# Column halves in the opening, separate buffers for the two halves of the recurrence, and the position-bias products moved to two norm gaps

## The chip, the cores and the metric

The kernel runs on one core of a Trainium2 chip, in one launch. The metric is device time in microseconds: the median over runs of the whole program. One further execution of the kernel before was profiled, and its trace gives every time below; times in the trace count from the start of its span.

## The reference, cut to what matters

A two-layer trunk over 256 tokens with 1024 features, all in float32. Layer 0 is a recurrent block and a dense SwiGLU of 3072 units; layer 1 is sparse attention and a mixture of 8 experts (top 2, 3584 units each). After each layer comes a gated embedding, and every stage begins with an RMS norm. The change sits in layer 0 and in the tables for the attention's position bias:

```python
def recurrent_block(xn, w_in, conv_w, conv_b, w_a, b_a, w_x, b_x, lam, w_out):
    gate, xr = jnp.split(xn @ w_in, 2, axis=-1)
    xr = causal_dwconv(xr, conv_w, conv_b)             # 4 taps along the tokens
    r = sigmoid(block_diag_linear(xr, w_a, b_a))
    i = sigmoid(block_diag_linear(xr, w_x, b_x))
    log_a = -8.0 * r * softplus(-lam)
    a = exp(log_a)
    u = sqrt(-expm1(2.0 * log_a)) * (i * xr)
    h = scan(h_t = a_t * h_{t-1} + u_t)
    return (gelu(gate) * h) @ w_out

# attention: bias_c = tbl[rel_bucket(dist_c)] on the compressed scores,
# bias_s, bias_w = tbl[rel_bucket(distance)] on the other two branches
```

## The kernel before

**Numbers.** Every large product is made of three products of rounded float32 (`fp32r`): each operand is split into a high part and the rest, and high times high, high times rest and rest times high are summed. Weights come in chunks of 1 MB (128 partitions x 2048 floats). The SP queue loads chunk n into `raw[n % 7]`; ScalarE (ACT) copies it to `whi` (`split_hi`, L558, three slots); VectorE (DVE) subtracts to get `wlo` (`split_lo`, L946). A load waits until DVE has done the chunk seven places before (`lo_done`), `split_hi` waits until TensorE (PE) has used the chunk three places before (`pe_used`). `hi_to(n)` and `lo_to(n)` do all splits up to chunk n - 1, so the place of these calls in each engine's program is its schedule; all orders are written out by hand, with semaphores between the engines.

**Chunks.** `C_IN` = 0 to 7 are the input projection (first the half for xr, blocks 0 to 7 of 128 features, two in each chunk, then the half for the gate, blocks 8 to 15), `C_OUT` = 8 to 11 the output projection, `C_FFN` = 12 onward the dense block (for each of 12 steps two chunks of gate and up columns, and one of down rows), then the embedding, key and value weights (`C_KV`), attention, the router `C_RT`, and from `C_MOE` the experts. The last stage, the second embedding, reads `C_MOE` + 0 to 4 again as slots behind the experts.

**Opening.** SP issues the input `X` in two halves of 128 tokens, `raw[0]`, `raw[1]`, seven small loads of parameter rows, then `raw[2]` onward. ACT's queue loads the constants `sq` (identity and three tables, 256 KB) and then the norm's scale `gain` (512 KB). GpSimd (POOL) clears `bd`, then loads the four block-diagonal gate matrices, `relb` and the next norm's scale. `norm_stats` and `rows_of` make the scaled rows `xn`, `norm_T` transposes them on PE in quarters (t, h) of 128 tokens by 512 features, `xT_hi` and `xT_lo` split the result into `xTh` and `xTl`. ACT does `hi_to(1)`, then the four `xT_hi`; DVE `lo_to(1)`, then the four `xT_lo`; PE waits for all four.

**Recurrent block.** `w_in(n)` multiplies the two blocks of a chunk into bank blk % 4 of `ps` by `transposed_product` (24 matmuls of 256 columns, L1507 to L1509). `xr(m)` copies a block to `xrp`, `conv(m)` makes `xc` on DVE with four instructions (L1050, L1053), `gate_products(half)` multiplies four blocks by `bd` (L1588, four instructions for each). Between them DVE works out softplus of lambda from `prm` (`lsp`, L1027 to L1046), whose rows PE transposes after `w_in(0)`. For each half of four blocks ACT does the sigmoids (`gates_of`), `decay_of` (exp and tanh), `root_of` (sqrt) and four `gelu`; DVE does `recur(half)`: squares, the products with `i_`, the root's product, four scans, and the product with the gelu. Both halves use the same `r_`, `i_`, `a_`, `s_`, so `gates_of(1)` waits for `y_done` of half 0. `y_hi` and `y_lo` split the result; PE multiplies the first two output chunks once `yl_done` is 1, and the last two (`rows_pair`) once it is 2.

**Position bias.** After the last `w_in`, PE multiplies the bucket table `relb` with one-hot rows `hotv` into bank 4 (L1609, the bias by distance) and in 30 matmuls of 16 columns into bank 5 (L1614, the compressed bias). DVE copies them to `rev` and `cbias`; POOL then writes `rev` to DRAM, once for each of 128 partitions (`bias_by_distance`, 3 MB, L517), from where the attention's table `tt` is read much later. ACT waits for the end of that write before its splits in the dense block (`rev_out`).

**Gaps.** At each norm inside the kernel PE has little to do. `keep_warm(bank, count)` fills two of these gaps with products of the identity (L1489, two instructions for each count): 24 before the second half of `N_FFN0`, 24 before `N_KV`. The tail's gate chunks are split by DVE in the order chunk 3, `norm_stats(6, ...)`, chunk 4.

## Time and profile before

| | us |
|---|---|
| runs (median; lowest to highest of 3) | 1626.21; 1624.53 to 1629.04 |
| the profiled execution's own time | 1624.09 |
| its span in the trace | 1622.3 |
| PE busy, share of the span | 1546.1 (95%) |
| DVE busy | 1250.1 (77%) |
| ACT busy | 1045.8 (64%) |
| recurrent block's input products start | 21.9 |
| dense block's first product | 123.0 |

The span runs from the first to the last instruction on the core; 1.8 us of the own time lie around it. Matmuls overlap, so a busy PE is not PE at its peak: start times a step apart tell its rate. PEclk is the share of full speed (2.4 GHz) that TensorE's clock was granted; 0.50 is 1.2 GHz. A row "idle before <- X" says what ended the idle time ahead of an instruction.

### The profile page before, as it was taken

Reading aid. Unit: us, or ns where it says so; the run is one execution under the profiler, and the core shown is the slowest. Engines: PE = TensorE matmul, PEld = TensorE weight load, DVE = VectorE, ACT = ScalarE, POOL = GpSimd, SP = SyncE. Lnnn points to the kernel's source line nnn. Section 1 sums busy time; section 2 is a strip of 40 time slices with the busy share of each in tenths; the row PEclk is TensorE's granted clock in tenths of the full one; section 3 lists DMA queues with packets and bytes.
Section 4 is the critical chain, followed back from the end, with each engine's and each line's share of the span. In section 5 each row is a group of like instructions: output and inputs, shape, how many; then the busy total and the mean of one; then the engine's idle time right before and its main releaser. Section 6 shows DMA issues by size and latency. Waiting matters only on the chain.

```text
span 1622.3 us, 21723 instructions
## 1 busy us (share of the span) xinstructions
PE 1546.1 (95%) x8169; PEld 1307.8 (81%) x8169; DVE 1250.1 (77%) x1028; ACT 1045.8 (64%) x994; POOL 25.3 (2%) x36
## 2 busy tenths in 40 slices
PE   5999999999867889999999999999999999999996
PEld 5889999989767778888888888888888888888885
DVE  5775444568458578898898898888889889889894
ACT  4754434466356357777777786776777777777764
POOL 1000000000000000000000000000000000000000
PEclk8989999999889989999999999999999999999998
DMA  9559555546301359999999999999999999999960
GB/s 317 174 98 293 187 183 186 186 155 218 120 1 53 125 212 357 371 349 361 370 346 362 368 353 354 372 351 352 374 350 352 376 348 351 379 350 348 379 244 26
DMA packets 209230, 448.24 MB, mean 276 GB/s; under 512 B 9291, under 2 KB 53419, under 8 KB 209180
## 3 DMA queue, kind: packets, MB, share of 16 engines
q1 hardware_dynamic: 204780, 431.41, 74.8%
q0 software_dynamic: 4112, 15.34, 3.8%
q10 hardware_dynamic: 288, 0.79, 0.1%
q8 instruction: 36, 0.59, 0.1%
q14 instruction: 14, 0.11, 0.0%
HBM read 442.26 MB, written 5.24 MB: 276 GB/s over the span
## 4 chain that ended last, share of the span: by engine, by line
PE 89%; DVE 7%; ACT 2%; DMA 1%; issue 1%; DVEq 0%; SPq 0%; ACTq 0%
PE ps L1478 23%; PE ps L1480 23%; PE ps L1479 23%; PE ps L1507 4%; PE ps L1508 4%; PE ps L1509 4%; PE ps L1941 2%; DVE wlo L946 1%; PE ps L1489 1%; DMA raw<-in_rg_w_in_dram 1%; DVE Ssb L1268 1%; DVE nmx L1272 1%; PE ps L1614 1%; ACT Psb L838 1%; DVE xTl L993 1%
## 5 line engine op out<-in xcount | busy, mean ns | idle before, releaser
L946 DVE TENSOR_TENSOR wlo<-raw,whi 128x2048 fp32r<-128x2048 f32 x409 | 931.8, 2281 | 248.6 <-ACT whi L558 246.6
L558 ACT ACTIVATE whi<-raw 128x2048 fp32r<-128x2048 f32 x409 | 780.0, 1909 | 369.4 <-PE ps L1480 264.0
L1478 PE MATMUL ps<-whi,xeh 128*128 128x512 f32 x896 | 359.1, 401 | 1.6 <-DVE xel L1350 1.6
L1480 PE MATMUL ps<-whi,xel 128*128 128x512 f32 x896 | 354.3, 395 | 0.0
L1479 PE MATMUL ps<-wlo,xeh 128*128 128x512 f32 x896 | 353.9, 395 | 0.0
L1480 PEld LDWEIGHTS ps<-whi,xel 128*128 128x128 f32 x896 | 168.5, 188 | 40.8
L1478 PEld LDWEIGHTS ps<-whi,xeh 128*128 128x128 f32 x896 | 168.5, 188 | 39.5 <-issue 1.8
L1479 PEld LDWEIGHTS ps<-wlo,xeh 128*128 128x128 f32 x896 | 168.6, 188 | 38.0
L1507 PE MATMUL ps<-xTh,whi 128*128 128x256 f32 x608 | 174.0, 286 | 11.4 <-DVE xTl L993 11.1
L1478 PE MATMUL ps<-whi,hth 128*128 128x512 f32 x448 | 178.5, 398 | 0.0
L1480 PE MATMUL ps<-whi,htl 128*128 128x512 f32 x448 | 177.2, 395 | 0.0
L1479 PE MATMUL ps<-wlo,hth 128*128 128x512 f32 x448 | 177.0, 395 | 0.0
L1508 PE MATMUL ps<-xTl,whi 128*128 128x256 f32 x608 | 172.8, 284 | 0.0
L1509 PE MATMUL ps<-xTh,wlo 128*128 128x256 f32 x608 | 172.8, 284 | 0.0
L1507 PEld LDWEIGHTS ps<-xTh,whi 128*128 128x128 f32 x608 | 117.5, 193 | 13.0 <-DVE xTl L993 8.9
L1508 PEld LDWEIGHTS ps<-xTl,whi 128*128 128x128 f32 x608 | 117.5, 193 | 0.5
L1509 PEld LDWEIGHTS ps<-xTh,wlo 128*128 128x128 f32 x608 | 117.5, 193 | 0.0
L1480 PEld LDWEIGHTS ps<-whi,htl 128*128 128x128 f32 x448 | 84.2, 188 | 20.4
L1479 PEld LDWEIGHTS ps<-wlo,hth 128*128 128x128 f32 x448 | 84.2, 188 | 19.6
L1478 PEld LDWEIGHTS ps<-whi,hth 128*128 128x128 f32 x448 | 84.2, 188 | 19.6
L1478 PE MATMUL ps<-whi,xTh 128*128 128x512 f32 (+1 forms) x160 | 61.8, 386 | 5.8 <-DVE wlo L946 3.9
L1479 PE MATMUL ps<-wlo,xTh 128*128 128x512 f32 (+1 forms) x160 | 60.5, 378 | 0.0
(297 smaller groups left out, 1512.7 us busy)
## 6 DMA issues: line engine op xcount, KB each, us to landing
raw<-in_moe_w_gu_dram SPq DMA_DIRECT2D x224, 1024.0 KB, 5.1
raw<-in_moe_w_down_dram SPq DMA_DIRECT2D x112, 1024.0 KB, 5.1
raw<-in_ffn_w_gu_dram SPq DMA_DIRECT2D x24, 1024.0 KB, 5.2
raw<-in_ffn_w_down_dram SPq DMA_DIRECT2D x12, 1024.0 KB, 5.0
raw<-in_rg_w_in_dram SPq DMA_DIRECT2D x8, 1024.0 KB, 12.5
raw<-in_ple_w_gate_dram SPq DMA_DIRECT2D x8, 1024.0 KB, 5.0
raw<-in_rg_w_out_dram SPq DMA_DIRECT2D x4, 1024.0 KB, 11.0
raw<-in_nsa_w_q_dram SPq DMA_DIRECT2D x4, 1024.0 KB, 5.9
```

What stands on the lines that cost most here:

```text
L558: nc.scalar.activation(whi[:, n % SPL, 0:width], raw[:, n % RAW, 0:width], ACT.Copy)\
L838: last = nc.scalar.activation(Psb[:, n % 2, br, 0:w], Ssb[:, n % 2, br, 0:w], ACT.Exp, bias=nmx[:, n % 2, br:br + 1], accum_out=rs[:, b, b ...
L946: v.tensor_tensor(wlo[:, n % SPL, 0:width], raw[:, n % RAW, 0:width], whi[:, n % SPL, 0:width].bitcast(F32), ALU.subtract).then_inc(lo_don ...
L993: v.tensor_tensor(xTl[:, 4 * h:4 * h + 4, P * t:P * t + P], ps[:, bank(t, h), :].rearrange("p (b n) -> p b n", n=P), xTh[:, 4 * h:4 * h + ...
L1268: v.tensor_tensor(Ssb[:, n % 2, :, 0:w], ps[:, n % 2, :].rearrange("p (r s) -> p r s", r=2)[:, :, 0:w], bias, ALU.add).then_inc(S_done, 1)
L1478: mm(to, sh, mh_, start=start, stop=False)
L1479: mm(to, sh, ml_, start=False, stop=False)
L1480: return mm(to, sl, mh_, start=False, stop=stop)
L1507: mm(to, wh[:, k, cs], xTh[:, k, :], start=a, stop=False)
L1508: mm(to, wh[:, k, cs], xTl[:, k, :], start=False, stop=False)
L1509: last = mm(to, wl[:, k, cs], xTh[:, k, :], start=False, stop=z)
L1941: last = nc.tensor.transpose(ps[:, 4, P * f:P * f + P], hm[:, j % 2, P * f:P * f + P], ident)
```

## The change

It has five parts. **Opening:** the norm's scale is issued first on ACT's queue, then only the identity; the other constants follow later on the same queue. POOL's loads wait for `raw[0]`. Chunk 0 is split in two column halves with the quarters' splits between them, PE runs 16 `keep_warm` ahead of block 0 and starts block 0 on the first half. **Recurrent block:** the second half gets buffers of its own in `xrp` and `xn`; the sigmoids become tanh with half the scale and the factors folded into later instructions; gate products are spread between the blocks; blocks 8 to 15 get eight banks; ACT's and DVE's orders change. **Bias by distance** moves to the `N_FFN0` gap, with 12 `keep_warm` in place of 24, and `rev` is copied after that norm. **Compressed bias** (23 different products in place of 30) replaces the 24 `keep_warm` ahead of `N_KV`. **Small orders:** the router's copy ahead of a split, and chunk 4 of the tail split ahead of the norm statistics.

```diff
@@ buffers
+        rev = sb("rev", [H, 384])
...
+        r2, i2 = xrp[:, 4:8, 0:S], xrp[:, 0:4, 0:S]
+        a2, s2 = (xn[:, n, :].rearrange("p (b s) -> p b s", s=S) for n in range(2))
+        r_of, i_of = (r_[:, :, :], r2), (i_[:, :, :], i2)
+        a_of, s_of = (a_[:, :, :], a2), (s_[:, :, :], s2)
@@ GpSimd
             pool.wait_ge(bd_zero, 1)
+            pool.wait_ge(raw_in[0], 16)
@@ ScalarE
-            act.dma_start(sq[:, :, :], square).then_inc(sq_in, 16)
             act.dma_start(gain[:, 0, :], g_mix[0]...)
+            act.dma_start(sq[:, 0, :], square[:, 0, :]).then_inc(ident_in, 16)
...
-            hi_to(1)
-            for t, h in quarters:
-                xT_hi(N_MIX0, t, h)
+            xT_hi(N_MIX0, 0, 0)
+            xT_hi(N_MIX0, 0, 1)
+            column_half_hi(0)
+            xT_hi(N_MIX0, 1, 0)
+            xT_hi(N_MIX0, 1, 1)
+            column_half_hi(1)
+            act.dma_start(sq[:, 1:4, :], square[:, 1:4, :]).then_inc(sq_in, 16)
             hi_to(3)
...
             def gates_of(half):
-                if half:
-                    act.wait_ge(y_done, 1)
...
-                        nc.scalar.activation(dst[:, b % 4, :], ps[:, 4 + b % 4, at_:at_ + S], ACT.Sigmoid,
-                                             bias=prm[:, 8 * v + b:8 * v + b + 1]).then_inc(ri_ev, 1)
+                        nc.scalar.activation(dst[half][:, b % 4, :], ps[:, 4 + b % 4, S * w:S * w + S], ACT.Tanh,
+                                             bias=hb[:, w, b:b + 1], scale=0.5).then_inc(ri_ev, 1)
...
             decay_of(0)
             hi_to(8)
-            gelu(0)
-            gelu(1)
+            gates_of(1)
+            decay_of(1)
             root_of(0)
             hi_to(9)
-            gelu(2)
-            gelu(3)
-            gates_of(1)
-            decay_of(1)
+            root_of(1)
+            for m in range(4):
+                gelu(m)
+            hi_to(10)
...
             y_hi(0)
-            hi_to(10)
             for m in range(4, 8):
                 gelu(m)
-            root_of(1)
             hi_to(11)
             y_hi(1)
...
-            act.wait_ge(rev_out, 16)
@@ VectorE
-            lo_to(1)
-            for t, h in quarters:
-                xT_lo(N_MIX0, t, h)
+            xT_lo(N_MIX0, 0, 0)
+            xT_lo(N_MIX0, 0, 1)
+            column_half_lo(0)
+            xT_lo(N_MIX0, 1, 0)
+            xT_lo(N_MIX0, 1, 1)
+            column_half_lo(1)
             lo_to(3)
...
             lo_to(8)
-            recur(0)
-            recur(1)
+            decay_squares(0)
+            decay_squares(1)
+            inputs_of(0)
+            scan_of(0)
+            lo_to(9)
+            y_of(0)
+            inputs_of(1)
+            y_lo(0)
+            scan_of(1)
             lo_to(10)
+            y_of(1)
             y_lo(1)
             lo_to(11)
...
             block_norm(H_OUT, C_OUT + 3, N_FFN0, 2)
+            dve.wait_ge(setup_ps, 2)
+            v.tensor_copy(rev[:, :], ps[0:H, 0, 0:384]).then_inc(rev_done, 1)
...
             for t, h in quarters:
                 xT_lo(N_KV, t, h)
+            dve.wait_ge(setup_ps, 3)
+            for b in range(TB):
+                o = 8 * H * (1 - b)
+                link(v.tensor_copy(cbias[:, b, :, :], ps[:, 3, o:o + NC * H].rearrange("p (c h) -> p h c", c=NC)))
...
-            lo_to(C_MOE + 2)
+            lo_to(C_MOE + 1)
             dve.wait_ge(pe_used, C_RT + 1)
             v.tensor_copy(lgT[:, :], ps[0:E, 0, 0:S]).then_inc(lgT_done, 1)
+            lo_to(C_MOE + 2)
             dve.wait_ge(lg_ps, 1)
...
             split_lo(C_MOE + 3, shift=c1)
+            split_lo(C_MOE + 4, shift=c1)
             norm_stats(6, 0)
             norm_stats(6, 1)
-            split_lo(C_MOE + 4, shift=c1)
@@ TensorE
             for t, h in quarters:
                 norm_T(N_MIX0, t, h)
-            pe.wait_ge(xT_done, 4)
+            keep_warm(3, 16)
...
+            for blk in range(2, 6):
+                in_block(blk)
             pe.wait_ge(prm_done, 1)
+            gate_products((0, 1))
+            in_block(6)
+            gate_products((2, 3))
+            in_block(7)
+            in_block(8)
+            gate_products((4, 5))
+            in_block(9)
+            in_block(10)
+            gate_products((6, 7))
+            for blk in range(11, 16):
+                in_block(blk)
...
             rows_pair(C_OUT + 2, 4, low_banks, xTh, xTl, between=N_FFN0)
-            keep_warm(7, 24)
+            pe.wait_ge(x_upd, 1)
+            mm(ps[0:H, 0, :], relb[:, :], hotv[:, 0, :], start=True, stop=True).then_inc(setup_ps, 1)
+            keep_warm(7, 12)
...
-            pe.wait_ge(psg_done, 1)
-            keep_warm(0, 24)
+            pe.wait_ge(psg_done, 4)
+            compressed_bias(range(23)).then_inc(setup_ps, 1)
             for t, h in quarters:
                 norm_T(N_KV, t, h)
```

The halves are split by `column_half_hi(part)` and `column_half_lo(part)`, one instruction each on columns 128 x part to 128 x part + 127 of all eight row groups. `in_block(blk)` is `transposed_product` for one block, into bank blk % 4 below 8 and bank blk - 8 from there, waiting for all 16 gate evacuations (`ri_ev`) from block 12 on. `decay_squares` is the first three instructions of the former `recur`, `inputs_of` the root's product, `scan_of` the four scans, `y_of` the product with the gelu. PE also waits for `rev_done` ahead of the dense block's first down product and for `setup_ev` ahead of the second key chunk's value rows.

## Rows read from the trace of the kernel before

**Rows 1.** The page's chain of work that ended last, by engine.

```profile
PE 89%; DVE 7%; ACT 2%; DMA 1%; issue 1%; DVEq 0%; SPq 0%; ACTq 0%
```

**Rows 2.** The same chain in order of time, opening: start us, us, what.

```profile
1.65 13.54 DMA raw<-in_rg_w_in_dram
```

**Rows 3.** DMA queues of the first 40 us: packets, MB, engine share.

```profile
q0 software_dynamic: 368, 1.05, 9.3%
```

**Rows 4.** Busy us and count by stretch; last: PEclk, DMA share, GB/s.

```profile
15.00:21.90 6.90, 0.01 (x1) 0.01 (x1) 4.75 (x6) 5.66 (x6) 0.00 (x0) 0.58 1.11 335
21.90:26.40 4.50, 4.50 (x21) 4.50 (x22) 4.40 (x2) 3.19 (x2) 0.00 (x0) 0.50 1.10 347
26.40:36.00 9.60, 9.60 (x82) 9.60 (x82) 5.17 (x21) 2.70 (x5) 0.00 (x0) 1.00 1.11 347
```

**Rows 5.** Timelines of ACT and DVE, opening and convolutions: start us, us, instruction.

```profile
22.20 1.91 ACT L558 ACTIVATE whi<-raw 128x2048 fp32r<-128x2048 f32 x1 [1.33 <-DMA raw<-in_rg_w_in_dram]
...
30.01 0.26 DVE L1027 COPY prm<-ps 128x96 f32<-128x96 f32 x1 [3.58 <-PE ps L1594]
...
36.30 0.41 DVE L1050 TENSOR_SCALAR xc<-xrp,prm 128x256 f32<-128x256 f32 x1
...
50.58 1.52 DVE L1053 SCALAR_TENSOR_TENSOR xc<-xrp,prm,xc 128x256 f32<-128x256 f32 x3
```

**Rows 6.** Groups by line and form, to 123 us: xcount, busy us, mean ns.

```profile
L658 ACT ACT_TABLE_LOAD x3 | 3.8, 1283 | 0.1
L946 DVE TENSOR_TENSOR wlo<-raw,whi 128x2048 fp32r<-128x2048 f32 x13 | 29.7, 2288 | 9.9 <-ACT whi L558 9.8
L1078 DVE TENSOR_TENSOR_SCAN r_<-a_,i_ 128x256 f32<-128x256 f32 x8 | 4.9, 671 | 0.1
L1070 DVE TENSOR_TENSOR r_<-a_ 128x1024 f32<-128x1024 f32 x2 | 2.4, 1222 | 7.7 <-ACT s_ L649 7.7
```

**Rows 7.** The chain again, gate and setup products.

```profile
58.83 3.53 PE ps L1588 x16
...
80.58 9.37 PE ps L1614 x60
```

**Rows 8.** The stretches at the clock's fall and its return.

```profile
84.00:85.00 1.00, 1.00 (x9) 1.00 (x8) 0.97 (x2) 1.00 (x1) 0.00 (x0) 0.71 0.00 0
...
94.00:95.00 1.00, 1.00 (x5) 0.79 (x4) 0.97 (x2) 0.00 (x0) 0.00 (x0) 0.67 0.00 0
```

**Rows 9.** Timelines of PE, DVE, ACT, the `N_FFN0` gap and behind.

```profile
115.54 5.52 PE L1489 MATMUL ps<-sq 128*128 128x128 f32 x48
...
118.58 1.41 DVE L987 SCALAR_TENSOR_TENSOR xn<-X,rstd,gain 128x512 f32<-128x512 f32 x2
...
135.87 3.72 ACT L558 ACTIVATE whi<-raw 128x2048 fp32r<-128x2048 f32 x2 [9.65 <-DMA bias_by_distance<-rev]
```

**Rows 10.** DMA queues of 110 to 126 us, as in rows 3.

```profile
q0 software_dynamic: 350, 1.61, 95.4%
q1 hardware_dynamic: 122, 0.12, 2.2%
```

**Rows 11.** DMA issues of 103 to 106 us: KB, us to landing.

```profile
raw<-in_ffn_w_gu_dram SPq DMA_DIRECT2D x1, 1024.0 KB, 37.3
```

**Rows 12.** Timelines of ACT and PE in the `N_KV` gap.

```profile
358.68 0.69 ACT L735 ACTIVATE psg<-ps,rstd 128x512 f32<-128x512 f32 x1 [0.61 <-PE ps L1480]
...
363.84 1.91 PE L1496 MATMUL ps<-sq,xn 128*128 128x128 f32 x16
```

**Rows 13.** DVE's timeline at the router.

```profile
567.45 0.17 DVE L1311 COPY lg<-ps 128x16 f32<-128x16 f32 x1 [0.47 <-PE ps L1874]
```

**Rows 14.** Waits of 1580 to 1623 us: us in total, times, longest.

```profile
PE ps L1478 <- DVE wlo L946: 3.9, 1, 3.9
```

**Rows 15.** ACT's timeline in the tail.

```profile
1594.59 1.92 ACT L558 ACTIVATE whi<-raw 128x2048 fp32r<-128x2048 f32 x1 [4.80 <-PE ps L1480]
```

**Rows 16.** The stretch behind that wait, as in rows 4.

```profile
1604.00:1606.00 2.00, 2.00 (x5) 1.61 (x6) 0.00 (x0) 0.00 (x0) 0.00 (x0) 0.50 0.03 8
```

More of the change, by code:

```diff
@@ L133, in trunk @@
         spare = sb("spare", [P, 16])
+        rev = sb("rev", [H, 384])
         rg = ExitStack()
         par_rows = sb("par_rows", [96, P], where=rg)
-        hotv = sb("hotv", [NB + 1, 2, 512], where=rg)
-        relb = sb("relb", [NB + 1, H], where=rg)
-        rev = sb("rev", [H, 512], where=rg)
         bd = sb("bd", [P, 2, KD, P], where=rg)
@@ L149, in trunk @@
         lsp = sb("lsp", [P, 6, KD], where=rg)
+        hb = sb("hb", [P, 2, KD], where=rg)
+        hotv = sb("hotv", [NB + 1, 2, 512], where=rg)
+        relb = sb("relb", [NB + 1, H], where=rg)
         rg.close()
@@ L568, in half_hi, with column_half_hi @@
                 last.then_inc(hi_done if part else hi_half, 1)
+                done[0] += part
+            def column_half_hi(part):
+                if part == 0:
+                    act.wait_ge(raw_in[0], 16)
+                cs = slice(P * part, P * part + P)
+                src = raw[:, 0, :].rearrange("p (k n) -> p k n", k=KD)[:, :, cs]
+                nc.scalar.activation(chunk_view(whi, 0, KD)[:, :, cs], src, ACT.Copy)\
+                    .then_inc(hi_done if part else first_hi, 1)
                 done[0] += part
@@ L647, in decay_of @@
                 for b in range(4 * half, 4 * half + 4):
-                    nc.scalar.activation(a_[:, b % 4, :], r_[:, b % 4, :], ACT.Exp, scale=lsp[:, 5, b:b + 1])
-                    last = nc.scalar.activation(s_[:, b % 4, :], r_[:, b % 4, :], ACT.Tanh, scale=lsp[:, 4, b:b + 1])
+                    for k, func, dst in ((5, ACT.Exp, a_of), (4, ACT.Tanh, s_of)):
+                        last = nc.scalar.activation(dst[half][:, b % 4, :], r_of[half][:, b % 4, :], func,
+                                                    bias=lsp[:, k, b:b + 1], scale=lsp[:, k, b:b + 1])
                     last.then_inc(at_done, 1)
@@ L1674, in _, with compressed_bias @@
             rows_pair(C_PG0 + 2, 4, low_banks, xTh, xTl)
-            pe.wait_ge(psg_done, 1)
-            keep_warm(0, 24)
+            def compressed_bias(blocks):
+                for j in blocks:
+                    at_ = 353 - CS * j
+                    last = mm(ps[:, 3, H * j:H * j + H], hotv[:, 1, at_:at_ + P], relb[:, :], start=True, stop=True)
+                return last
+            pe.wait_ge(psg_done, 4)
+            compressed_bias(range(23)).then_inc(setup_ps, 1)
             for t, h in quarters:
```

122 lines of the change are left out of this document (64 added, 58 removed).

## The prediction, made before the change was run

> **What bounds the kernel.** I read the page's chain first: PE holds 89% of it, so outside a few places the kernel is PE's instruction stream, and what an edit takes out of that stream or its waits is gained at the end [rows 1]. Then, on each engine's timeline, the places where PE isn't at full rate. In the opening PE starts its products only at 21.9 us, because `raw[0]` lands at 15.2 us and the splits of a whole chunk and of four quarters follow [rows 2, 4]. It starts at half clock: 21 matmuls in 4.5 us, 0.214 us each, then 82 in 9.6 us, 0.117 us each [rows 4]. One block of 24 costs 2.9 us at full clock. In the recurrent block's end PE does 60 setup instructions of 16 columns, 9.4 us, whose cover (the wait for the first half of y) ends 2 us earlier; the clock falls to half in that stretch at about 84.4 us and returns at 94.5 us [rows 7, 8].
>
> **Opening.** Today POOL's four gate-matrix loads, `relb` and the next scale, 1.05 MB, share the engines with `raw[0]`: 9.3% of 40 us, 3.7 us [rows 3]. The deferred 192 KB of `sq` are 0.6 us at 335 GB/s [rows 4]. Without both, `raw[0]` lands at 15.2 - 4.3 = 10.9 us [rows 2]. The scale lands about 1 us earlier too, since it no longer stands behind `sq`, so the norm's rows are ready near 11. From there: quarters (0, 0) and (0, 1) on ACT before 10.9, first column half on ACT (half of about 1.9 us, plus overhead) to 12.0, on DVE to 13.4, two more quarters to 14.7, second half to 15.9. PE would be let go at 14.4, but its 32 warming instructions, queued ahead, take 0.21 us each while the clock is half. I put the clock's return at about 15.5 us (4.5 us of dense work brought it back in both places [rows 4, 8]), so block 0 starts near 17.0 at full clock and block 1 ends at 22.8, against 29.5 today.
>
> That lead of 6.7 us doesn't pass through. The next thing late is DVE: the convolutions need `prm`, whose copy stands behind the split of chunk 2, so behind the landing of `raw[2]`. Today the copy is at 30.0 us and waited only for PE [rows 5]. `raw[2]` lands at 22.2 today [rows 5]; the bytes ahead of it fall only by what POOL then still has to send. Bounds 19 and 22.2; I take 20.8. Split on ACT 1.9, on DVE 2.3: copy at 25.0, 5 us earlier, less 0.25 for the new half biases and 0.3 of semaphore steps. DVE's convolution stretch then runs as today (36.3 to 52.1 us for six blocks with two splits between [rows 5]), 4.3 us earlier, with no slack: 3.9 for two blocks and 2.3 for a split.
>
> **Recurrent block.** PE: blocks 4 and 5 end at 34.5, gates 0 and 1 (0.88 us each: 3.53 for 16 instructions [rows 7]) at 36.5, block 6 at 39.4, gate 3 waits for its convolution until 41.7 and ends at 42.6. From there PE has no wait: ten blocks less one (9 x 2.88 = 25.9) and four gates (3.5) end at 72.0, against 79.6. ACT: nine table loads of 1.28 us stand between the first sigmoid and the norm today (three of them in one group [rows 6]); tanh shares exp's table (they alternate today with no load between), so one sqrt, one gelu and the norm's sqrt stay, 7.7 us less work. Gates 4 to 7 are through at 58.4, decay at 61.7 (8 x 0.41). DVE (1.22 us for 1024 columns, 2.44 for four scans, 2.3 a split [rows 6]): squares of half 1 to 65.4, root product and scans of half 0 to 69.1, chunk 8 to 71.3, y to 72.5, `y_hi` to 73.55, `y_lo(0)` to 74.9. PE waits 2.9 us from 72.0, then does two output chunks of 5.5 us each: 85.9. `y_lo(1)` is due at 83.1 and chunk 10 at 85.4, just in time. Today those two chunks run from 89.9 to 103.2, with 2.4 us lost at half clock. **The pair starts 17.3 us earlier.** Of it the 60 setup instructions are most; the separate buffers are what lets y come before them.
>
> The wait of 2.9 us may cost the clock: bound 2.4 us as today. I take nothing: in the tail PE idled from about 1600.0, and the clock, at 0.68 over 1603 to 1604, fell at 1603.4, 3.4 us into the idle time [rows 14, 16].
>
> **`N_FFN0` gap.** Today 48 warming instructions last 5.4 us from 115.5 us, to 120.9; the rows they cover for are ready at 119.3 and 120.0 [rows 9]. The new order has the bias product (0.96 us today) and 24 of them (2.7 us), ending at 119.2. The dense block then starts at 121.4 instead of 123.0: 1.5 us. `rev` is copied after the last split of the norm, so nobody waits for it before the down product, 23 us later.
>
> **The write of 3 MB.** Call S the dense block's start. Today the write is issued at 101.9 us, S - 21, and ends near 136 [rows 9]; now it is issued at about S + 1.2 and, taking as long, ends near S + 35. While it ran alone with the weights it left them 2.2% of the engines, 0.12 MB in 16 us, against its own 95.4% [rows 10], and a weight chunk issued at 104.5 us took 37.3 us to land [rows 11]. So no chunk lands until S + 35. All up to chunk 19 have landed before S, since DMA idles while PE does the output projection; PE has used them at S + 45.5 (six gate chunks of 5.75, two down chunks of 5.5). Chunk 20 lands some 5 us behind the write, and with 4.2 us of splitting is ready at S + 44 to 45. I take nothing, bound 2 us. ACT's removed wait for the write was 9.6 us, but PE had no wait there, so it gives nothing.
>
> The Trainium skill ("DMA: Bandwidth & Descriptors", Queues, rings and completion order) has each DMA engine round-robin between queue rows at packet granularity. By it the write's 350 packets would let some 350 weight packets through, not 122; chunk 20 would come sooner and the sum would stay. The trace disagrees in number, and the row decides.
>
> **`N_KV` gap.** PE is free at 358.5 us, but must now wait for all four sigmoids, 359.4 [rows 12]. Then 46 instructions (23 products, two each): 60 of them had 0.112 us each for 3.9 us and 0.22 each after the clock fell [rows 7, 8]. So 35 at 0.112 and 11 at 0.22: 6.35 us, to 365.7, against 363.84 today [rows 12]. With the 16 transposes at half clock too the first product is 2.5 us later than today, and up to 2.0 us more go before the clock is back. Bounds: 0.5 us lost if the clock stays up, 4.5 if not; as the transposes also work towards its return I take 3.5. The two copies to `cbias` and the mask (1.5 us on DVE) delay the split of chunk `C_KV` + 1 to 374, needed at 375.4: hidden.
>
> **Small orders.** The router's copy before the split lets PE's answer return under the split: DVE's wait of 0.47 us ahead of the logits' copy goes, 0.4 us [rows 13]. In the tail PE waits 3.9 us for chunk 4's split [rows 14], which DVE holds back behind the norm statistics although ACT had it ready at 1596.5 [rows 15]. DVE is idle there, so it's ready at 1598.9, before PE asks; the statistics are bound by ACT's squares and stay. The 3.9 us go whole, and with them the half clock behind the wait [rows 16], for which I take half of today's 2.4 us, 1.2: 5.1. Once the first sigmoids are let go the order behind is as today.
>
> **Sum.** 17.3 + 1.5 - 3.5 + 0.4 + 5.1 = 20.8 us. Against the profiled execution's own 1624.1 that gives 1603.3; the median of the runs is 2.1 above it, 1605.4. I say 1604.5.
>
> **Rivals.** (a) POOL's loads now stand against `raw[1]` and `raw[2]` instead of `raw[0]`: `raw[2]` lands up to 3.7 us later than today [rows 3], at 25.9, and everything behind it moves by 5.1: 1609.6, or 1607 halfway. For it: DVE has no slack. Against: `raw[1]` is well on its way when POOL starts. Chance 0.2. By the same rule of the Trainium skill (same page and section) POOL's queue gets an equal turn from then on; it would be this case. (b) The clock falls in the 2.9 us wait and the sum loses 2.4: 1607. Chance 0.15. (c) The clock stays up in the `N_KV` gap and `raw[2]` is early: 3.0 and 1.5 more, 1600. Chance 0.1. (d) The write starves the dense block: it ends after S + 36, and each further microsecond is one of PE. At 41 us it costs 5: 1609.5, chance 0.08. Beyond S + 57 it eats the whole 20.8 and the kernel is slower, say 1630; for it, the trace has no stretch where both run at the dense block's pace; against, its bytes are the same as today. Chance 0.03. (e) The change does nothing measurable, the opening's and the end's leads being both given back in the convolutions: 0.02. The forecast itself: 0.42, own range 1601.5 to 1608.
>
> The range takes (a), (b), the mild (d) and most of (c): 1600 to 1611. A measurement of this kernel tells about 0.3%, 5 us, from no change: faster 0.95, same 0.02, slower 0.03.
>
> **What would show it.** `raw[0]` landing near 11; block 0 near 17 at full clock; the copy of `prm` near 25; PE's only long wait in the block before the output products, near 72 to 75, the pair at 86; the dense block at 104; no wait of PE before S + 45; PE's clock down at `N_KV`; no wait in the tail. Wrong would be above all a late `raw[2]`, a wait at chunk 20, or a missed conflict in the new order of ACT and DVE.

## The result, and the profile after

| | median us | runs | ratio to before |
| --- | --- | --- | --- |
| before, same chip | 1626.68 | 4, 1624.53 to 1629.04 | |
| after | 1611.79 | 4, 1609.58 to 1612.92 | 0.9906 [0.9889, 0.9924] |

The change makes the kernel 14.9 us faster by the medians. The prediction said 1604.5 with a range of 1600 to 1611: right in sign, but over a quarter of the 20.8 us that its sum forecast is missing, and the time lies 0.8 us above the range. The profiled execution after took 1611.26 with a span of 1609.2, against 1622.3 before: 13.1 us between the spans. Up to the experiments, each time below is from one of these two traces.

The chain by engine (page) has less of PE than in [rows 1], and more of DMA:

```profile
PE 84%; DVE 7%; DMA 3%; ACT 3%; issue 1%; SPq 1%; DVEq 0%; ACTq 0%
```

The opening answers to [rows 4, 5]. ACT's and DVE's timelines (start us, us, instruction) have the first column half split at 11.32, chunk 2 at 18.45 in place of 22.20, and the copy of `prm` at 22.60 in place of 30.01. The first convolution is at 31.44, only 4.9 us earlier: `raw[3]` landed late and ACT waited 3.92 us for it. Each time in brackets is the idle time ahead of the instruction, with what ended it:

```profile
11.32 1.05 ACT L588 ACTIVATE whi<-raw 128x1024 fp32r<-128x1024 f32 x1
...
18.45 1.92 ACT L569 ACTIVATE whi<-raw 128x2048 fp32r<-128x2048 f32 x1 [2.36 <-DMA raw<-in_rg_w_in_dram]
27.29 1.91 ACT L569 ACTIVATE whi<-raw 128x2048 fp32r<-128x2048 f32 x1 [3.92 <-DMA raw<-in_rg_w_in_dram]
```

```profile
22.60 0.25 DVE L1064 COPY prm<-ps 128x96 f32<-128x96 f32 x1
...
31.44 0.41 DVE L1089 TENSOR_SCALAR xc<-xrp,prm 128x256 f32<-128x256 f32 x1
```

From the end of the in-blocks (the input projection's blocks) on, PE's timeline shows the places that matter: the restart at 75.82, the first dense product at 107.28, the wait at chunk 20 (152 to 154), the `N_KV` gap, and the first product after the router:

```profile
75.82 0.77 PE L1535 MATMUL ps<-whi,xTh 128*128 128x512 f32 x1 [4.02 <-DVE xTl L1101]
107.28 0.36 PE L1564 MATMUL ps<-xTh,whi 128*128 128x256 f32 x1 [0.84 <-DVE xTl L1027]
153.64 0.35 PE L1564 MATMUL ps<-xTh,whi 128*128 128x256 f32 x1 [0.39 <-DVE wlo L968]
344.37 7.84 PE L1741 MATMUL ps<-relb,hotv 33*128 33x16 f32 x46 [0.78 <-ACT psg L757]
352.14 3.67 PE L1553 MATMUL ps<-sq,xn 128*128 128x128 f32 x16
356.46 0.55 PE L1564 MATMUL ps<-xTh,whi 128*128 128x256 f32 x1 [0.65 <-DVE xTl L1027]
393.78 0.39 PE L1564 MATMUL ps<-xTh,whi 128*128 128x256 f32 x1 [0.35 <-DVE wlo L968]
574.54 0.50 PE L1535 MATMUL ps<-whi,xeh 128*128 128x512 f32 x1 [1.60 <-DVE xel L1407]
```

The stretches (as in [rows 4], the clock third from the end) show it at half in two of them. In the restart wait it falls at about 73.7 (0.85 over 73 to 74 is 1.00 for 0.7 us and 0.50 for 0.3), after 1.9 us of idle time, and is back near 80.5. In the gap it falls near 346.8, 2.4 us into the 46 instructions, and is back near 360.4:

```profile
73.00:74.00 1.00, 0.00 (x0) 0.00 (x0) 1.00 (x2) 0.67 (x1) 0.00 (x0) 0.85 0.57 135
...
76.00:78.00 2.00, 2.00 (x5) 1.62 (x6) 2.00 (x4) 1.28 (x1) 0.00 (x0) 0.50 0.31 106
...
346.00:348.00 2.00, 2.00 (x15) 2.00 (x14) 1.65 (x4) 1.47 (x6) 2.00 (x3) 0.69 0.00 0
348.00:350.00 2.00, 2.00 (x11) 2.00 (x11) 1.58 (x3) 0.05 (x1) 1.48 (x4) 0.50 0.83 176
```

Lead means an instruction's start in the trace of the kernel before, less that of its twin in the trace after:

| place | before | after | lead |
| --- | --- | --- | --- |
| output products start | 89.88 | 75.82 | 14.1 |
| `N_FFN0` gap starts | 115.54 | 101.37 | 14.2 |
| first dense product | 123.00 | 107.28 | 15.7 |
| down product behind chunk 20, near 317 | 317.35 | 302.27 | 15.1 |
| a query product behind the gap | 402.73 | 393.78 | 8.95 |
| first router product | 560.71 | 553.57 | 7.1 |
| first product after the router | 582.05 | 574.54 | 7.5 |
| ACT in the tail [rows 15] | 1594.59 | 1587.06 | 7.5 |
| end of the span | 1622.3 | 1609.2 | 13.1 |

So 6.1 us are lost in the `N_KV` gap, 0.65 at chunk 20, and 1.8 in the attention; the router gives 0.4 of these back, and the tail adds 5.6.

### The profile page after: what moved, and what is told of

It reads as the page before. It is cut to its first block, busy times and chain, and to the rows that moved or that the text cites. A ratio compares the mean times of both kernels' runs of the same rounds, so it can differ in the third digit from the quotient of the medians.

```text
span 1609.2 us, 21619 instructions
## 1 busy us (share of the span) xinstructions
PE 1541.8 (96%) x8115; PEld 1306.7 (81%) x8115; DVE 1250.6 (78%) x1031; ACT 1039.8 (65%) x989; POOL 25.2 (2%) x36
## 4 chain that ended last, share of the span: by engine, by line
PE 84%; DVE 7%; DMA 3%; ACT 3%; issue 1%; SPq 1%; DVEq 0%; ACTq 0%
PE ps L1535 23%; PE ps L1537 22%; PE ps L1536 22%; PE ps L1564 3%; PE ps L1566 3%; PE ps L1565 3%; DMA raw<-in_ffn_w_gu_dram 2%; DVE wlo L968 2%; PE ps L2011 2%; DMA raw<-in_rg_w_in_dram 1%; ACT whi L569 1%; DVE Ssb L1323 1%; DVE nmx L1327 1%; PE ps L1553 1%; PE ps L1913 1%
## 5 line engine op out<-in xcount | busy, mean ns | idle before, releaser
L968 DVE TENSOR_TENSOR wlo<-raw,whi 128x2048 fp32r<-128x2048 f32 (+1 forms) x408 | 929.7, 2282 | 250.9 <-ACT whi L569 248.6
L569 ACT ACTIVATE whi<-raw 128x2048 fp32r<-128x2048 f32 (+1 forms) x408 | 778.2, 1909 | 366.0 <-PE ps L1537 263.6
```

The costliest lines, as they stand in the source:

```text
L569: nc.scalar.activation(whi[:, n % SPL, 0:width], raw[:, n % RAW, 0:width], ACT.Copy)\
L968: v.tensor_tensor(wlo[:, n % SPL, 0:width], raw[:, n % RAW, 0:width], whi[:, n % SPL, 0:width].bitcast(F32), ALU.subtract).then_inc(lo_don ...
```

## The experiments

For every run the table has the median, its ratio to before on the same chip, and from its trace three times: the first dense product, from there to the query product that stands at 393.78 above (D: the dense block and the `N_KV` gap), and from there to the first product after the router (Q: the attention). D is 279.7 and Q 179.3 in the kernel before. The intervals of the ratios are 2.7 us to each side. By them only `orders_only`, `split_write`, `mixed_bias`, `stacked_bias` and `stacked_all` are told apart from the change; for the others the argument rests on the places in the traces, of which each kernel has one, while the four runs of one kernel lie up to 5.7 us apart (`all_three`). In the change and the eight kernels that leave PE's, ACT's and DVE's work ahead of it as it is, the first dense product comes anywhere from 106.71 to 108.14, so a difference of a microsecond there says little.

| kernel | median us | ratio, 95% | first dense | D | Q | span |
| --- | --- | --- | --- | --- | --- | --- |
| after | 1611.79 | 0.9906 [0.9889, 0.9924] | 107.28 | 286.5 | 180.8 | 1609.2 |
| orders_only | 1619.00 | 0.9951 [0.9934, 0.9967] | 123.66 | 279.7 | 179.5 | 1617.3 |
| warm_restart | 1608.10 | 0.9878 [0.9861, 0.9894] | 105.56 | 285.9 | 180.2 | 1606.3 |
| pool_no_wait | 1612.36 | 0.9912 [0.9896, 0.9929] | 110.33 | 283.8 | 180.8 | 1609.3 |
| gates_sigmoid | 1611.44 | 0.9906 [0.9890, 0.9923] | 110.21 | 283.8 | 180.7 | 1609.3 |
| split_write | 1644.56 | 1.0106 [1.0089, 1.0123] | 106.93 | 319.7 | 180.7 | 1642.0 |
| split_rows | 1608.69 | 0.9894 [0.9878, 0.9911] | 107.88 | 282.8 | 180.8 | 1605.9 |
| wide_bias | 1610.55 | 0.9898 [0.9881, 0.9915] | 106.71 | 286.5 | 180.8 | 1608.4 |
| gap_full_rows | 1611.87 | 0.9912 [0.9896, 0.9929] | 107.79 | 283.6 | 180.8 | 1607.1 |
| gap_warm | 1609.45 | 0.9900 [0.9884, 0.9917] | 107.61 | 285.7 | 178.6 | 1606.6 |
| bias_in_stream | 1614.93 | 0.9930 [0.9914, 0.9947] | 108.14 | 290.5 | 179.8 | 1613.0 |
| mixed_bias | 1619.87 | 0.9949 [0.9933, 0.9966] | 108.04 | 297.2 | 180.0 | 1619.7 |
| all_three | 1616.43 | 0.9924 [0.9908, 0.9941] | 105.67 | 295.9 | 179.7 | 1615.7 |
| stacked_bias | 1604.44 | 0.9867 [0.9850, 0.9883] | 107.58 | 280.2 | 180.8 | 1603.2 |
| warm_split | 1608.94 | 0.9891 [0.9874, 0.9907] | 105.60 | 285.8 | 181.1 | 1607.1 |
| stacked_all | 1601.45 | 0.9847 [0.9830, 0.9863] | 105.62 | 279.7 | 180.8 | 1601.0 |

**orders_only**, the kernel before with the two small orders alone.

```diff
-            lo_to(C_MOE + 2)
+            lo_to(C_MOE + 1)
             dve.wait_ge(pe_used, C_RT + 1)
             v.tensor_copy(lgT[:, :], ps[0:E, 0, 0:S]).then_inc(lgT_done, 1)
+            lo_to(C_MOE + 2)
...
             split_lo(C_MOE + 3, shift=c1)
+            split_lo(C_MOE + 4, shift=c1)
             norm_stats(6, 0)
             norm_stats(6, 1)
-            split_lo(C_MOE + 4, shift=c1)
```

> The kernel before, with nothing of the change but its two orders of VectorE's work: both low halves of the tail's input split ahead of the norm's statistics, and the router's transposed scores copied ahead of the low half that stood in front of them. Theory: the lead grew by 0.4 us at the router and by 5.6 us in the tail in the changed kernel, and neither hangs on the rest of the change; so this is faster than before by 5.5 to 6 us. Rival: part of the tail's gain came with the clock phase that the rest of the change set; then it is below 4 us.

The tail, from ACT's split at 1595.14 to the end, is 5.5 us shorter; the router's part is 0.3 us. The 3.9 us wait of [rows 14] is gone and PE's longest wait there is 1.6 us. Both were sized well and stand by themselves. The medians differ by 8.9 us on this chip and the spans by 5.0. By its interval the gain is 5.4 to 10.7 us, so the 5.0 lie just outside it; the expectation of 5.5 to 6 is inside.

**warm_restart**, keep-warm products in the restart wait.

```diff
             pe.wait_ge(gelu_done, 4)
+            keep_warm(0, 16)
             pe.wait_ge(yl_done, 1)
```

> The changed kernel, with 16 keep-warm products put between the wait for the fourth Gelu of the in-product and the wait for the first low half of the out-product's input, where TensorE stood for 4.02 us from 71.8 on. Theory: that wait lets the clock fall, the first 11 out products run at 0.43 to 80.6, and this costs about 2.4 us of the lead; with the 16 the clock stays up, the out products still start at about 75.8 (the wait is set by VectorE), and the kernel is faster by about 2.4 us, at the least 1.5. Rival: the 16 outlast the wait or the later out products wait for their inputs anyway; then the out product ends within 0.5 us of where it did and the time is the same.

PE's timeline and its stretches: the 32 instructions last 3.74 us, the output products start 0.4 us later than in the change, and the clock stays at 1.00:

```profile
72.12 3.74 PE L1546 MATMUL ps<-sq 128*128 128x128 f32 x32
76.26 0.50 PE L1535 MATMUL ps<-whi,xTh 128*128 128x512 f32 x1 [0.40 <-DVE xTl L1101]
```

```profile
76.00:78.00 2.00, 1.74 (x8) 1.43 (x9) 2.00 (x5) 1.78 (x1) 0.00 (x0) 1.00 0.57 198
```

The first dense product comes 1.7 us earlier than in the change, which is about the 2.4 us of the half clock (75.8 to 80.5) less the later start. All four kernels with these products have it at 105.56 to 105.67, below the 106.71 to 108.14 of the nine without, so the gain is no scatter, though it may be anything from 1.0 to 2.6 us. The product after the router comes 2.9 us earlier, the 1.2 us between being a shorter D and Q.

**pool_no_wait** and **gates_sigmoid**, parts of the change undone.

```diff
-            pool.wait_ge(raw_in[0], 16)
```

```diff
-                        nc.scalar.activation(dst[half][:, b % 4, :], ps[:, 4 + b % 4, S * w:S * w + S], ACT.Tanh,
+                        nc.scalar.activation(dst[half][:, b % 4, :], ps[:, 4 + b % 4, S * w:S * w + S], ACT.Sigmoid,
```

> The changed kernel without the wait of GpSimd's queue for the first half of the opening's weights, so that its small loads are issued as early as in the kernel before. Theory: their many small packets then share the DMA engines with the first half, which lands 2 to 5 us later; block 0 starts at 18 to 21 in place of 15.87, and the kernel is slower by 1 to 4 us. Against that: the fourth block's weights, which landed late at 27.3 and held the first convolution, would land earlier, since the small loads are then out of their way; if that is what sets the in-blocks' end, the time is the same.

> The changed kernel with the gates of the recurrent block computed by Sigmoid in place of Tanh, nothing else changed (so the gates have other values): it puts back the table loads that the tanh form did away with, two for each pair of blocks as in the kernel before, at 1.28 us each. Theory: ScalarE is on the path of the in-blocks through the gates that the scan waits for, so each load put back that stands in front of a gate costs up to 1.28 us: 2 to 5 us slower than the changed kernel. Rival: TensorE's own work covers them and the lead came from the order of the loads alone: within 1 us of the changed kernel.

The second leaves the factors of the tanh form as they are, so its gates have other values. Without the wait the first half is split at 16.36 in place of 11.32 and block 0 starts at 19.42 in place of 15.87, as expected. ACT no longer waits for `raw[3]`, as expected too, but splits it at 28.16, as it is late itself; the first dense product is 3.05 us later. With the sigmoids ACT has the four loads back, and PE waits 6.42 us at the restart in place of 4.02; the first dense product is 2.9 us later. Yet both kernels take the change's time, 0.6 us more and 0.3 less by the medians, where 1 to 4 and 2 to 5 us more were expected. In the traces D is 2.7 us shorter: what was lost in the recurrent block came back in the `N_KV` gap. In both, the 46 instructions start 2.8 us later than in the change, last 7.0 us, and the clock is back at 357.4 and 357.2 in place of 360.4. Whether the later start caused the shorter stretch, the runs don't show (see `split_rows`).

**wide_bias**, **gap_full_rows** and **gap_warm** ask what in the gap lets the clock fall.

```diff
@@ wide_bias
-                    last = mm(ps[:, 3, H * j:H * j + H], hotv[:, 1, at_:at_ + P], relb[:, :], start=True, stop=True)
+                    last = mm(ps[:, 3, H * j:H * j + P].rearrange("p (c h) -> p c h", h=H), hotv[:, 1, at_:at_ + P],
+                              relb[:, :].unsqueeze(1).broadcast_to([NB + 1, 8, H]), start=True, stop=True)
@@ gap_full_rows
+                    last = mm(ps[:, 3, H * j:H * j + H], ident, ident[:, 0:H], start=True, stop=True)
@@ gap_warm
+            pe.wait_ge(psg_done, 1)
+            keep_warm(0, 8)
             pe.wait_ge(psg_done, 4)
```

> The changed kernel, with each of the 23 compressed-bias products in the key/value gap 128 columns wide in place of 16 (the same 16 columns of the small table read eight times; the next product overwrites the surplus). Nothing else differs. Theory: the 46 instructions of 16 columns let TensorE's clock fall two microseconds into them, and the gap then costs their stretched time (7.84 us), the 16 others at 3.67 us and a first product at half clock to 360.3, against 5.2 us for the group at full clock and no half clock behind it. Then the clock reads near 1.00 through the gap, the group lasts about 5.2 us (46 at some 0.11 us), and the kernel is faster by 4 to 5.5 us. Rival: the clock falls because of the wait before the group, or because the products have only 33 rows; then the clock falls as it did, the wider group lasts longer (8 to 10 us), and the kernel is slower by 0 to 3 us.

> The changed kernel with the 23 compressed-bias products replaced by 23 of the same output size (16 columns) that read the 128-row identity in both operands; it leaves out the compressed bias, so its attention is another and its time stands only for this gap. The wait of some 0.8 us ahead of the group stays. Theory A (the operands of 33 rows let the clock fall): the clock stays near 1.00 through the gap, the 46 instructions take about 5.2 us, no half clock follows, faster by about 5 us. Theory B (the wait ahead of the group lets it fall): the clock falls two to three microseconds into the group as before, group near 7.8 us, the same time.

> The changed kernel with 8 keep-warm products (some 1.8 us at full clock, both operands 128 rows) put into the wait of 0.78 us ahead of the compressed-bias products in the key/value gap. Theory B (that wait lets the clock fall): the clock stays up, the group takes 5.2 us in place of 7.84 and the 16 transposes 1.9 in place of 3.67; less the 0.2 to 1 us that the 8 outlast the wait, faster by 4 to 5 us. Theory A (33 rows): the clock falls within the group all the same, and the time is the same or up to 1 us slower.

It falls in all three, at about 346.0, 347.9 and 347.6, so each theory as written there failed: it isn't the 16 columns alone, nor the 33 rows alone, nor the wait in front. What differs is how long the clock then stays down: 13.6 us in the first, as in the change, 6.8 and 10.2 in the others. `gap_full_rows` reads the identity and leaves out the compressed bias, so only its gap counts.

**bias_in_stream** and **mixed_bias** move or dilute the products.

```diff
...
-            pe.wait_ge(psg_done, 4)
-            compressed_bias(range(23)).then_inc(setup_ps, 1)
+            pe.wait_ge(psg_done, 1)
+            keep_warm(0, 24)
...
             transposed_product(C_KV, 1, ps[:, 1, 0:S]).then_inc(pe_used, 1)
+            compressed_bias(range(23)).then_inc(setup_ps, 1)
...
```

> The changed kernel with the 23 compressed-bias products taken out of the gap and put behind the second product of the key/value step, where TensorE has work on both sides, and the kernel before's 24 keep-warm products back in the gap. If the clock holds through the group there: the gap's loss of about 6.2 us comes back, the group costs 5.2 us on the path that TensorE sets, faster by about 1 us. If operands of 33 rows by themselves let the clock fall (theory A): the fall moves with them, 7.8 us for the group and half clock behind it, slower than the changed kernel by 2 to 5 us.

```diff
@@ mixed_bias
-            compressed_bias(range(23)).then_inc(setup_ps, 1)
+            for j in range(11):
+                compressed_bias(range(j, j + 1))
+                keep_warm(0, 1)
...
                     last = mm(to, wl[:, k, cs], xTh[:, k, :], start=False, stop=z)
+                    if k < len(between) and len(between[k]):
+                        compressed_bias(between[k])
...
```

> The changed kernel with its compressed-bias products diluted: in the key/value gap 4 keep-warm products, the wait for the last gate, then 11 bias products each followed by a keep-warm product of 128 rows and 128 columns; the other 12 one at a time behind the product triples of the first two key/value products. The theory so far: neither 33 rows alone nor 16 columns alone lets the clock fall, an unbroken run of about 5 us of such products does, and a mixture with full products does not. Then the clock stays at 1.00 from 340 to 366, the gap is about 8.7 us as in the kernel before, the 12 products in the stream cost 2.7 us, and the kernel is faster than the changed one by 3 to 4 us (by more or less with the length of the half-clock stretch that is saved). Rival: half of them is still too much and the clock falls; then the same or up to 3 us slower than the changed kernel.

In the stream, with PE busy at full clock ahead of them and busy behind them, the same 46 start at 358.86 and last 8.02 us, and the clock goes from 1.00 to 0.53 between 360 and 362:

```profile
360.00:361.00 1.00, 1.00 (x12) 1.00 (x11) 0.00 (x0) 0.52 (x2) 0.00 (x0) 1.00 1.11 353
361.00:362.00 1.00, 1.00 (x7) 1.00 (x7) 0.00 (x0) 0.00 (x0) 0.00 (x0) 0.53 1.09 345
```

So the clock falls in the group with no idle time of PE near it (the nearest is the 1.39 us ahead of the first product, at 352.94). The kernel is 3.1 us slower than the change, within the 2 to 5 of theory A, but that theory had failed in `gap_full_rows`. The mixture lost it twice: near 350.8 in the gap, and again near 367.8 amid the diluted products of the stream, which run from 360.1 to 373.4; D grew by 10.7 us, and the kernel is 8.1 us slower than the change, which neither the theory (3 to 4 us faster) nor its rival (up to 3 slower) had.

> The changed kernel with the 16 keep-warm products at the restart of the in-product's wait, the scratch write in four parts of all 16 heads, and the diluted bias products, together. If the three losses are separate: 2.4 and 0.65 and 3 to 4 us, a sum of 6 to 7 us below the changed kernel, near 1605 us. If the clock of the attention sets itself afresh in each kernel (its stretch took 140.7 to 143.0 us in the kernels so far), up to 2 us more or less.

`all_three`, which has the mixture with both other repairs, came out at 1616.4 where 1605 was expected. Its clock falls twice as well, near 346.8 and 367.2, and D is 9.4 us longer than in the change.

**stacked_bias**, fewer such instructions.

```diff
-                    sp.dma_start(hotv[:, :, :], hot).then_inc(hot_in, 16)
+                    sp.dma_start(hotv[0:NB + 1, :, :], hot).then_inc(hot_in, 16)
+                    for a in (1, 2):
+                        rows = slice((NB + 1) * a, (NB + 1) * (a + 1))
+                        sp.dma_start(hotv[rows, 1, CS * a:512], hot[:, 1, 0:512 - CS * a])
...
-                    last = mm(ps[:, 3, H * j:H * j + H], hotv[:, 1, at_:at_ + P], relb[:, :], ...)
+                    last = mm(ps[:, 3, H * j:H * (j + n)], hotv[0:k, 1, at_:at_ + P], relb[0:k, 0:H * n], ...)
...
+            pe.wait_ge(psg_done, 1)
+            keep_warm(0, 16)
             pe.wait_ge(psg_done, 4)
-            compressed_bias(range(23)).then_inc(setup_ps, 1)
+            compressed_bias(range(0, 23, 3)).then_inc(setup_ps, 1)
```

> The changed kernel with the 23 compressed-bias products done as 8: three shifted copies of the 33 rows of the one-hot table stand under one another in 99 partitions, and the small bias table stands three times on the diagonal of a 99 by 48 tile, so that one product gives three blocks (16 instructions in place of 46). Ahead of them 16 keep-warm products fill the wait for the last gate, and the whole of both lasts as long as the 48 keep-warm instructions of the kernel before. Theory (a run of some 5 us of such products lets the clock fall, a run of 1.8 us does not): the clock stays at 1.00 from 340 to 366, the first key/value product starts 8.7 to 9 us after the last of the gate product in place of 12.9, and the kernel is faster than the changed one by 5.5 to 6.5 us up to there. Rival (any such product makes it fall): the clock falls all the same, and the gain is only that of 30 fewer instructions, 2 to 4 us.

PE's timeline and the stretches of the gap: 16 instructions last 1.87 us, and the clock is 1.00 throughout (all of 335 to 385 us):

```profile
343.54 3.73 PE L1553 MATMUL ps<-sq 128*128 128x128 f32 x32
347.11 1.87 PE L1749 MATMUL ps<-relb,hotv 99*128 99x48 f32 x16
352.15 0.36 PE L1571 MATMUL ps<-xTh,whi 128*128 128x256 f32 x1 [1.39 <-DVE xTl L1034]
```

```profile
346.00:348.00 2.00, 2.00 (x21) 2.00 (x19) 1.65 (x4) 1.47 (x6) 2.00 (x3) 1.00 0.00 0
348.00:350.00 2.00, 2.00 (x20) 2.00 (x20) 1.58 (x3) 0.68 (x3) 1.59 (x3) 1.00 0.77 162
```

D is 280.2, 6.3 us less than in the change, and 0.5 above the kernel before, which is the stall at chunk 20. The edit altered three things at once: 16 instructions in place of 46, 99 rows by 48 columns in place of 33 by 16, and 32 full ones ahead of them. `gap_warm`, with 16 full ones ahead of the 46, lost the clock; which of the three keeps it here, no run separates.

**split_write** and **split_rows**, the 3 MB write in four parts.

```diff
+            for q in range(4):
+                if q:
+                    pool.wait_ge(fh_done, q + 1)
-            pool.dma_start(scratch, rev[:, 0:384].unsqueeze(1).broadcast_to([H, P, 384])).then_inc(rev_out, 16)
@@ split_write
+                hs = slice(4 * q, 4 * q + 4)
+                pool.dma_start(scratch[hs], rev[hs, 0:384].unsqueeze(1).broadcast_to([4, P, 384])).then_inc(rev_out, 16)
@@ split_rows
+                pool.dma_start(scratch[:, 32 * q:32 * q + 32], rev[:, 0:384].unsqueeze(1).broadcast_to([H, 32, 384])).then_inc(rev_out, 16)
@@ both
-            pool.wait_ge(rev_out, 16)
+            pool.wait_ge(rev_out, 64)
```

> The changed kernel, with the write of the position table to its scratch rows cut in four parts of four heads, the second to fourth issued as the feed-forward's half chunks 2, 3 and 4 free their buffers, so that weight loads can pass between them. Theory: the one write (35.2 us to landing) keeps the weight loads of chunks 20 and 21 behind it (38.4 us to landing), and this costs the 0.65 us stall of the dense product at 152 to 154; in parts the loads land sooner, the stall is gone, and the kernel is faster by about 0.6 us, which is near what can be told. Rival: the bytes are the same and so is the delay: the same stall, or a later one, and no change in time.

> The changed kernel with the scratch write in four parts again, now each part from all 16 heads to 32 of the 128 scratch rows, so that every part reads the same 16 partitions as the one write did; the parts are issued behind half chunks 2, 3 and 4 as in the last one. Theory (the four-head parts moved at 22 to 36 GB/s where the one write moved at about 100 because each part read only four partitions, and the weight loads crept at the write's pace): here each part lands in about 8 to 9 us at about 100 GB/s, weight loads pass between the parts, the 0.65 us stall at chunk 20 is gone: faster than the changed kernel by 0 to 1 us, and some 33 us faster than the four-head split. Rival (the number of separate writes is what slows the loads): again slower than the changed kernel by more than 10 us.

The DMA queues of 120 to 125 us (packets, MB, engine share), in the change, in `split_write` and in `split_rows`:

```profile
q0 software_dynamic: 105, 0.48, 95.8%
```

```profile
q0 software_dynamic: 28, 0.13, 25.3%
```

```profile
q1 hardware_dynamic: 1548, 1.83, 106.6%
```

Parts of four heads had a quarter of the engines' time, 25.3% for 95.8%, and moved at a quarter of the pace, and while one was under way the weights moved no faster than it (0.03 MB against 0.12 over 130 to 135): PE waited 28.8 us at three chunks, and the kernel is 33 us slower than the change, where the expectation had 0.6 us faster and its rival the same. The Trainium skill ("DMA: Bandwidth & Descriptors", Why a DMA increments its semaphore by 16 and not by 1) says that a transfer is spread over the largest number of engines, up to 16, that divides the outermost size of both sides; that would be 4 of 16 here, and the 25.3% agree. Parts from all 16 partitions land in 9.6 to 10.5 us each, the weights have the engines between them, and the stall is gone. D fell by 3.7 us, of which 0.65 are the stall and the rest a clock that fell at 348.1 and came back at 354.9:

```profile
344.29 6.54 PE L1744 MATMUL ps<-relb,hotv 33*128 33x16 f32 x46 [0.78 <-ACT psg L760]
```

```profile
348.00:349.00 1.00, 1.00 (x8) 1.00 (x7) 0.96 (x3) 0.00 (x0) 1.00 (x3) 0.55 1.05 119
```

The group starts within 0.1 us of where it does in the change (344.37), has the same instructions and the same wait ahead of it, and yet the clock falls 1.4 us later and is away half as long. So its time in the trace doesn't decide, and part of the differences in D may be scatter from one execution to the next; one trace of each kernel can't tell.

**warm_split** and **stacked_all**, the repairs together.

> The changed kernel with the 16 keep-warm products at the in-product's wait and the scratch write in four parts of all 16 heads. Theory of separate losses: 2.4 to 3 us and 0.65 us add up, 3 to 3.6 us below the changed kernel, by profile a span near 1606. Theory of the gap's phase: both shift the time at which the gap is reached, and its loss, 6.2 us in the changed kernel, lies anywhere from 3.0 to 6.3 us: then the sum can be 0 to 3 us better than that, and the lead before the gap and the one behind it differ by another amount than 6.2.

> All three repairs on the changed kernel: keep-warm products at the in-product's wait, the write in four parts of all heads, the stacked bias products. With the clock held in the gap nothing is left there to vary, and the gains add up: 2.4 to 3, 0.65 and 6.2, a sum of 9 to 10 us, a span near 1600, some 26 us below the kernel before. Rival: the attention's clock takes back up to 2 us of it; or the clock still falls in the gap, then near 1604.

With the 46 instructions still in the gap, two repairs give what one gives: D is 285.8 again (half clock from 344.8 to 358.5), so the 3 us that `split_rows` had gained there are gone, though the stall stays away. With the stacked products D is 279.7, exactly that of the kernel before, and the repairs add up: the first product after the router comes 8.4 us earlier than in the change, for 1.7, 0.65 and 6.1 us. The median is 1601.45 us, 24.3 us below the kernel before on the same chip, and the interval of its ratio doesn't touch that of the change.

## Why the prediction was wrong, step by step

**Opening: start right, next late thing missed.** Block 0 at 15.9 (17.0), the copy of `prm` at 22.6 (25.0), `raw[2]` split at 18.5 (20.8). Block 0 was early because the 32 warming instructions ran at full clock: they last 3.74 us and the clock reads 1.00 from 0 to 30 us, where the forecast had it at half until 15.5. Rival (a) put POOL's bytes against `raw[2]`; they fell on `raw[3]`, split at 27.3 (their queue had 42.5% and 46.4% of the engines over 15 to 20 and 20 to 25 us). It brought the first convolution to 31.4, where the forecast's 32.0 had it for another reason. `pool_no_wait` shows the wait to be worth 3 us up to the dense block.

**Recurrent block: right.** In-blocks end at 71.8 (72.0), the first low half at 75.8 (74.9), the table loads from the first gate to the norm fell from nine to three, and the four that `gates_sigmoid` puts back cost 2.9 us.

**The restart wait: this step failed.** The prediction said "I take nothing", reading from the tail that the clock outlives 3.4 us of idle time. (The stretch it quotes for that, 0.68 over 1603 to 1604, is in the trace but not among [rows 16], whose row is the next, at 0.50.) Here it fell after 1.9 us. Output products began at 75.8 for 74.9, 0.9 us late, and the half clock took the other 2.3 us, which the forecast had counted as saved: a lead of 17.3 forecast, 14.1 had. `warm_restart` gives 1.7 us back up to the dense block. Rival (b), with 0.15, was the case. One occurrence is no bound for how long the clock survives a wait: `pool_no_wait` waits as long at the same place, and its clock falls 3.3 us in.

**`N_FFN0` gap: right,** 1.55 us for 1.5.

**The write: mechanism right, taken at 0, cost 0.65.** Chunk 20 was ready at 153.5, S + 46.2, where the forecast had S + 44 to 45. The two loads behind the write took 38.4 us to land. From 130 to 135 us the queues had 110 packets of the write, 0.51 MB, and 111 of the weights, 0.11 MB, 97.5% and 6.5% of the engines; from their issue at 111.2 to 125 the weights had none. The Trainium skill ("DMA: Bandwidth & Descriptors", Queues, rings and completion order) says that an engine takes the queues in turn packet by packet. By the count of 130 to 135 the trace agrees, and a packet of the write is then four and a half times one of the weights; by [rows 10] and the stretch before 125 it doesn't.

**`N_KV` gap: the term that was mis-sized, 3.5 against 6.1.** This step failed too, in size. The forecast let the clock fall 3.9 us into the group, as in [rows 7, 8], and charged half of at most 2.0 us for the products behind it. It fell at 2.4 us and was away for 13.6. The group lasted 7.84 us for 6.35, the first product behind it came 4.4 us later against its twin than without the gap's loss, for 2.5, and the half clock then lasted 4.0 us more, which is about the whole 2.0. The upper bound of 4.5 had the transposes and these 2.0 us in it; what it hadn't was a clock that falls 1.5 us sooner. The seven kernels that have these 46 instructions in the gap (`gap_warm` behind 16 full ones) and no wait in the dense block but the short stall at chunk 20 show D from 282.8 to 286.5, 3.1 to 6.8 us above the kernel before, the stall's up to 0.8 us in it; 3.5 is inside, and the change sits at the far end. Why, stays open.

**Attention: not forecast, 1.8 us.** Q lies between 178.6 and 181.1 with the same instructions in the attention. `orders_only`, which has none of the change near it, also does a good part of the second block's `vcb` products at half clock (2.74 us against 1.89 before, 3.28 in the change), so the clock there varies without the change. But 14 of the 15 kernels with the change have a Q above those of both kernels without it (179.3 and 179.5), so a share of the change isn't ruled out. The cause stays open.

**Router and tail: right,** 0.4 for 0.4 and 5.6 for 5.1.

In sum 14.1 + 1.6 - 0.65 - 6.1 - 1.8 + 0.4 + 5.6 = 13.15 us, the 13.1 of the spans, against 20.8. Against the forecast that is 3.1 us less before the dense block, 2.6 in the gap, 1.8 in the attention and 0.65 at chunk 20, and 0.5 more in the tail.

## What to carry to other kernels

Setup products with few rows or columns aren't filler: count what happens to PE's clock as well as their own time, and try to stack them so that they are few and fuller, which here, behind 16 full products, was worth 6 us where widening, diluting and moving them was worth nothing or cost up to 8. A wait of PE ahead of heavy work may be worth filling with full products even if another wait of that length kept its clock for longer. And a microsecond won ahead of a stretch at half clock may not arrive: two parts of this change were worth 3 us up to the dense block in their traces and nothing that four runs can show at the end.

## What the runs showed of the hardware that wasn't expected

The time at half clock that began in the same 46 instructions was 6.8, 10.2 or 13.6 us (split_rows, gap_warm, the change), and it was 6.8 and 13.6 with the group starting at the same time, 344.3. In a group at full PE occupancy, with products on both sides, the clock fell (360 to 362 above), and so it did in 46 instructions of 33 rows by 128 columns (8.1 us) and of 128 rows by 16 columns (7.1 us), while in 48 of 128 by 128 in the same place (358.48 to 364.00 in the kernel before) it read 1.00. A broadcast write from 16 partitions moved about 100 GB/s (0.48 MB in 5 us); parts of 768 KB from 4 partitions took 21 to 38 us each where parts from 16 took 9.6 to 10.5. While either write ran, the other queue's loads moved less than it did: nothing and then 0.11 MB in 5 us against 0.51, and 0.03 against 0.12.
